# Routing marks made by GpSimd and ScalarE instead of VectorE, a new order on ScalarE and TensorE, and eight pieces of the mix loaded at once

### Which function is being tuned?

```python
h = x + W_out( sigmoid(gate_ssd) * A + sigmoid(gate_attn) * B )   # A, B: SSD and attention, projected
y = h + PEER(RMSNorm(h))

def block(xb):                                    # in peer, a block of 128 tokens
    q = (xb @ w_q).reshape(tb, PEER_HEADS, 2, PEER_D_KEY // 2)
    s = jnp.einsum("thmd,mkd->thmk", q, sub_keys)
    s_top, i_top = lax.top_k(s, K)                # 16 of 128, for each head and half
    cand = (s_top[:, :, 0, :, None] + s_top[:, :, 1, None, :]).reshape(tb, PEER_HEADS, K * K)
    cand_idx = (i_top[:, :, 0, :, None] * PEER_N_KEYS + i_top[:, :, 1, None, :]).reshape(...)
    best, pos = lax.top_k(cand, K)
    expert = jnp.take_along_axis(cand_idx, pos, axis=-1)
    gate = jax.nn.softmax(best, axis=-1)
    ...
```

### What does the change do?

In `route`, for blocks 0 to 8, GpSimd subtracts the slot's position from the list of begins (and the rank), ScalarE turns each difference into a mark by two passes over 128 x 2048 (relu, then relu of 1 - x; abs, then relu of 1 - x), and GpSimd multiplies and folds as before. VectorE makes the marks of the last block alone, and `topf` and the positions get two buffers. ScalarE's order gets the two pairs of passes of block n-1 around the root of block n+2; both halves of the queries now come before the turn of block n-1's results (TensorE) and its copy (ScalarE). `expert_tok` is written at the block's end. In `mix` the first eight pieces are loaded into the eight slices of `mixed`, which are written later, so that none waits for a buffer. The diff, cut to its core:

```diff
+        landed = lambda k: mixed[:, k, :] if k < DC else piece[k % 2][:]
...
                 def load_piece(k):
-                    if k >= 2:
+                    rows = (yn_feat, o_feat)[k // DC][k % DC * P:(k % DC + 1) * P, :]
+                    if k < DC:
+                        sp.dma_start(mixed[:, k, :], rows).then_inc(first_in[k], 16)
+                        return
+                    if k >= DC + 2:
                         sp.wait_ge(src_lo, k - 1)
-                    rows = (yn_feat, o_feat)[k // DC][k % DC * P:(k % DC + 1) * P, :]
                     sp.dma_start(piece[k % 2][:], rows).then_inc(piece_in[k % 2], 16)
...
                 def piece_hi(k):
-                    act.wait_ge(piece_in[k % 2], 16 * (k // 2 + 1))
-                    if k >= DC:
+                    if k < DC:
+                        act.wait_ge(first_in[k], 16)
+                    else:
+                        act.wait_ge(piece_in[k % 2], 16 * ((k - DC) // 2 + 1))
                         act.wait_ge(src_used, k - DC + 1)
-                    nc.scalar.activation(src[0][:, k % DC, :], piece[k % 2][:], ACT.Copy).then_inc(src_hi, 1)
+                    nc.scalar.activation(src[0][:, k % DC, :], landed(k), ACT.Copy).then_inc(src_hi, 1)
...
-                    nc.vector.tensor_tensor(src[1][:, k % DC, :], piece[k % 2][:], src[0][:, k % DC, :].bitcast(F32),
+                    nc.vector.tensor_tensor(src[1][:, k % DC, :], landed(k), src[0][:, k % DC, :].bitcast(F32),
...
-                    pool.wait_ge(marked[1], n + 1)
+                    pool.wait_ge(pos_done, n + 1)
+                    for j, against in enumerate((begins, rank)):
+                        if n:
+                            pool.wait_ge(pick_done[j], n)
+                        nc.gpsimd.tensor_tensor(hit[j][:], against[:].unsqueeze(1).broadcast_to([P, SLOTS, TOPK]),
+                                                place[n % 2][j][:].unsqueeze(2).broadcast_to([P, SLOTS, TOPK]), ALU.subtract).then_inc(apart[j], 1)
                     for j, rows in ((0, slice(0, 8)), (1, slice(8, 16))):
                         pool.wait_ge(marked[j], n + 1)
                         h4 = hit[j].rearrange("p (h s) r -> p h s r", h=PHEADS)
-                        nc.gpsimd.tensor_tensor(h4, h4, topf[:, rows, :].unsqueeze(2).broadcast_to([P, PHEADS, TOPK, TOPK]),
+                        nc.gpsimd.tensor_tensor(h4, h4, topf[n % 2][:, rows, :].unsqueeze(2).broadcast_to([P, PHEADS, TOPK, TOPK]),
                                                 ALU.mult).then_inc(folded[j], 1)
...
+                def marks(n, j):
+
+                    if n == TB - 1:
+                        return
+                    act.wait_ge(apart[j], n + 1)
+                    nc.scalar.activation(hit[j][:], hit[j][:], (ACT.Relu, ACT.Abs)[j]).then_inc(away[j], 1)
+                    act.wait_ge(away[j], n + 1)
+                    nc.scalar.activation(hit[j][:], hit[j][:], ACT.Relu, bias=one[:, 0:1], scale=-1.0).then_inc(marked[j], 1)
...
                 for n in range(TB):
+                    if n:
+                        marks(n - 1, 0)
                     if n + 2 < TB:
                         root(n + 2)
+                    if n:
+                        marks(n - 1, 1)
+                    if n + 2 < TB:
                         scale_rows(n + 2)
                         scale_features(n + 2)
                     gates_of(n)
                     if n + 2 < TB:
                         keep_queries(n + 2, 0)
+                        keep_queries(n + 2, 1)
                     if n:
                         keep_turned(n - 1)
-                    if n + 2 < TB:
-                        keep_queries(n + 2, 1)
                 keep_turned(TB - 1)
...
                         turn_rows(n + 2, 1)
-                        queries(n + 2, 0)
+                        for half in range(2):
+                            queries(n + 2, half)
                     if n:
                         turn(n - 1)
-                    if n + 2 < TB:
-                        queries(n + 2, 1)
                 turn(TB - 1)
...
                     dve.wait_ge(dve_q, n * PER + links[0])
-                    if n:
+                    if n >= 2:
                         for j in range(2):
-                            dve.wait_ge(pick_done[j], n)
-                    if 1 <= n <= GB:
-                        nc.vector.scalar_tensor_tensor(out=expert_tok[:, n - 1, :], in0=pick[1][:], scalar=float(KEYS), in1=pick[0][:],
-                                                       op0=ALU.mult, op1=ALU.add)
-                    nc.vector.tensor_copy(topf[:, 8:16, :], topi[:, 8:16, :])
-                    nc.vector.tensor_copy(topf[:, 0:8, 0:1], topi[:, 0:8, 0:1])
-                    step(nc.vector.scalar_tensor_tensor(out=topf[:, 0:8, 1:TOPK], in0=topi[:, 0:8, 1:TOPK], scalar=1.0,
+                            dve.wait_ge(pick_done[j], n - 1)
+                    top_of, at = topf[n % 2], place[n % 2]
+                    nc.vector.tensor_copy(top_of[:, 8:16, :], topi[:, 8:16, :])
+                    nc.vector.tensor_copy(top_of[:, 0:8, 0:1], topi[:, 0:8, 0:1])
...
-                    nc.vector.tensor_tensor(hit[0][:], begins[:].unsqueeze(1).broadcast_to([P, SLOTS, TOPK]),
-                                            posf[0][:].unsqueeze(2).broadcast_to([P, SLOTS, TOPK]), ALU.is_le).then_inc(marked[0], 1)
-                    for j, (below, of) in enumerate(((16, posf[0]), (40, posi[0]), (56, posi[1]))):
-                        ins = nc.vector.scalar_tensor_tensor(out=posf[1 + j][:], in0=posf[0][:], scalar=float(below), in1=of[:],
+                    for to, below, of in ((at[1], 16, at[0]), (posf[0], 40, posi[0]), (posf[1], 56, posi[1])):
+                        ins = nc.vector.scalar_tensor_tensor(out=to[:], in0=at[0][:], scalar=float(below), in1=of[:],
                                                              op0=ALU.is_lt, op1=ALU.mult)
                     step(ins)
                     settle()
-                    step(nc.vector.tensor_tensor(posf[1][:], posf[1][:], posf[2][:], ALU.max))
+                    step(nc.vector.tensor_tensor(at[1][:], at[1][:], posf[0][:], ALU.max))
                     settle()
-                    nc.vector.tensor_tensor(posf[1][:], posf[1][:], posf[3][:], ALU.max).then_inc(pos_done, 1)
-                    dve.wait_ge(pos_done, n + 1)
-                    nc.vector.tensor_tensor(hit[1][:], rank[:].unsqueeze(1).broadcast_to([P, SLOTS, TOPK]),
-                                            posf[1][:].unsqueeze(2).broadcast_to([P, SLOTS, TOPK]), ALU.is_equal).then_inc(marked[1], 1)
+                    nc.vector.tensor_tensor(at[1][:], at[1][:], posf[1][:], ALU.max).then_inc(pos_done, 1)
+                    if 1 <= n <= GB:
+                        for j in range(2):
+                            dve.wait_ge(pick_done[j], n)
+                        nc.vector.scalar_tensor_tensor(out=expert_tok[:, n - 1, :], in0=pick[1][:], scalar=float(KEYS), in1=pick[0][:],
+                                                       op0=ALU.mult, op1=ALU.add).then_inc(pick_taken, 1)
...
+                    against, op = ((begins, ALU.is_le), (rank, ALU.is_equal))[j]
+                    dve.wait_ge(pos_done, n + 1)
+                    dve.wait_ge(pick_done[j], n)
+                    nc.vector.tensor_tensor(hit[j][:], against[:].unsqueeze(1).broadcast_to([P, SLOTS, TOPK]),
+                                            place[n % 2][j][:].unsqueeze(2).broadcast_to([P, SLOTS, TOPK]), op).then_inc(marked[j], 1)
```

More of the change, by code:

```diff
@@ L1537, in mix @@
         whole = lambda t: t.rearrange("p a b -> p (a b)")
+        first_in = [sem(f"m_first_in{k}") for k in range(DC)]
         piece_in = [sem(f"m_piece_in{b}") for b in range(2)]
@@ L1696, in route @@
         topi = sb("r_topi", [P, 16, TOPK], U32)
-        topf = sb("r_topf", [P, 16, TOPK])
+        topf = [sb(f"r_topf{b}", [P, 16, TOPK]) for b in range(2)]
         cand = sb("r_cand", [P, PHEADS, CANDS])
@@ L1702, in route @@
         posi = [sb(f"r_posi{j}", [P, SLOTS], U32) for j in range(2)]
-        posf = [sb(f"r_posf{j}", [P, SLOTS]) for j in range(4)]
+        place = [[sb(f"r_place{b}{j}", [P, SLOTS]) for j in range(2)] for b in range(2)]
+        posf = [sb(f"r_posf{j}", [P, SLOTS]) for j in range(2)]
         rank, begins = sb("r_rank", [P, TOPK]), sb("r_begins", [P, TOPK])
@@ L1711, in route @@
         g2 = sb("g2", [P, DC])
-        eps = sb("r_eps", [P, 1])
+        eps, one = sb("r_eps", [P, 1]), sb("r_one", [P, 1])
         ms, rt = sb("r_ms", [P, 2]), sb("r_rt", [P, 2])
@@ L1730, in route @@
         dve_q, dve_f, pos_done, gate_done = (sem(f"r_{n}") for n in ("dve_q", "dve_f", "pos_done", "gate_done"))
+        pick_taken = sem("r_pick_taken")
+        apart, away = ([sem(f"r_{n}{j}") for j in range(2)] for n in ("apart", "away"))
         marked, folded, pick_done = ([sem(f"r_{n}{j}") for j in range(2)] for n in ("marked", "folded", "pick_done"))
```

(25 more changed lines are left out.)

### What did one profiled run look like?

The page is one execution under the profiler, slowest core; times in us unless marked ns, Lnnn a source line. Parts: engine busy times, 40 slices in busy tenths (PEclk is TensorE's granted clock), DMA queues, the critical chain, the costliest instruction groups (busy, mean ns, idle before and its releaser), DMA issues. The chain is left out here.

```text
span 4969.2 us, 67121 instructions
## 1 busy us (share of the span) xinstructions
PE 4480.4 (90%) x22876; PEld 3654.2 (74%) x22876; DVE 3526.3 (71%) x7392; ACT 1506.4 (30%) x2678; POOL 2052.4 (41%) x1766
## 2 busy tenths in 40 slices
PE   7999999377699979888389599999999999999999
PEld 6888889244344458666377489999989899889888
DVE  3000000587578633299999599999999999999999
ACT  3111110266467622122188222222222222222221
POOL 4122210220245411044476455555555555555554
PEclk9999999689799989999699799999999999999999
DMA  4222221200412053211057999999999899999998
GB/s 133 85 85 85 83 75 45 65 27 22 180 50 71 20 190 108 88 39 39 28 144 213 357 336 338 331 338 339 336 327 338 322 336 341 330 337 336 328 336 295
DMA packets 377689, 978.57 MB, mean 197 GB/s; under 512 B 31128, under 2 KB 157240, under 8 KB 377400
## 3 DMA queue, kind: packets, MB, share of 16 engines
q0 software_dynamic: 156416, 575.12, 31.6%
q1 hardware_dynamic: 204176, 391.02, 23.2%
q10 hardware_dynamic: 16976, 11.01, 0.7%
HBM read 858.96 MB, written 116.75 MB: 196 GB/s over the span
## 5 line engine op out<-in xcount | busy, mean ns | idle before, releaser
L2501 PE MATMUL e_ph<-e_x,e_u 128*128 128x384 f32 x6144 | 1210.2, 339 | 29.7 <-DVE e_x L2566 15.9
L2501 PEld LDWEIGHTS e_ph<-e_x,e_u 128*128 128x128 f32 x6144 | 1099.0, 189 | 99.8 <-POOL e_u L2474 17.1
L2523 PE MATMUL e_po<-e_v,e_w 128*128 128x512 f32 x3840 | 990.0, 393 | 51.0 <-DVE e_v L2599 40.1
L2523 PEld LDWEIGHTS e_po<-e_v,e_w 128*128 128x128 f32 x3840 | 711.9, 188 | 168.3 <-DVE e_v L2599 40.4
L2481 POOL DMA_INDIRECT e_row<-in_v_exp,expert_tok x512 | 604.7, 1181 | 485.1 <-DVE e_tok L2626 434.5
L2481 POOL DMA_INDIRECT e_row<-in_u_rows,expert_tok x512 | 595.7, 1164 | 498.6 <-DVE e_row L2615 449.2
L321 PE MATMUL proj_acc<-xn,w_tile 128*128 128x512 f32 (+1 forms) x3456 | 678.5, 358 | 4.8 <-POOL w_tile L349 4.8
L2626 DVE SCALAR_TENSOR_TENSOR e_tok<-e_row,e_slot,e_tok 128x1024 f32<-128x1024 f32 x512 | 651.4, 1277 | 9.6 <-DMA e_tok<-h_tok_dram 9.6
L321 PEld LDWEIGHTS proj_acc<-xn,w_tile 128*128 128x128 f32 x3456 | 575.6, 188 | 107.5 <-POOL w_tile L349 5.0
L2615 DVE SCALAR_TENSOR_TENSOR e_row<-e_row,e_tok 128x1024 f32<-128x1024 f32 x512 | 619.9, 1216 | 1.0 <-DMA e_row<-in_u_rows,expert_tok 1.0
L2446 ACT ACTIVATE e_w<-e_act 128x384 fp32r<-128x384 f32 x256 | 134.7, 526 | 1253.2 <-DVE e_act L2580 1253.2
(11 more groups left out here) (327 smaller groups left out, 6225.4 us busy)
## 6 DMA issues: line engine op xcount, KB each, us to landing
e_u_raw<-in_u_exp SPq DMA_DIRECT2D x128, 512.0 KB, 6.8
e_v_raw<-in_v_exp SPq DMA_DIRECT2D x128, 512.0 KB
e_g<-gates_dram SPq DMA_DIRECT2D x128, 384.0 KB, 6.7
gates_dram<-g_out SPq DMA_DIRECT2D x5, 8192.0 KB, 30.4
feat_dram<-proj_out POOLq DMA_DIRECT2D x50, 640.0 KB, 5.7
w_raw<-in_w_feat SPq DMA_DIRECT2D x50, 512.0 KB, 5.3
raw<-feat_dram SPq DMA_DIRECT2D x22, 640.0 KB, 5.8
mx_gate<-feat_dram SPq DMA_DIRECT2D x16, 640.0 KB, 4.0
```

Source lines behind the costliest of these rows:

```text
L2501: ins = nc.tensor.matmul(ph[q % 2][:, 0:tn], u[b][j][:, kk, :], xs[m][:, kk, t0:t0 + tn], start=(i == 0), stop=(i == 3 * DC - 1))
L2523: ins = nc.tensor.matmul(out, w[b][j][:, blk * P:(blk + 1) * P], v[2 * odd + b][m][:, half * HALF:(half + 1) * HALF], start=(n == 0 and (f ...
```

### What were the times without the change?

| | us |
|---|---|
| time, median of 3 runs (4960.63 to 4979.0) | 4972.12 |
| the profiled execution's own time | 4970.86 |
| its span | 4969.2 |
| TensorE busy, of the span | 4480.4 (90%) |
| VectorE busy | 3526.3 (71%) |
| GpSimd busy | 2052.4 (41%) |
| ScalarE busy | 1506.4 (30%) |

### Did it help?

Slower: a run takes 0.92% more time than it did.

| | before | after |
|---|---|---|
| time, median (4 runs each) | 4968.07 us | 5015.38 us |
| range | 4960.63 to 4979.0 | 5008.51 to 5018.65 |
| ratio, 95% interval | | 1.0092 [1.0069, 1.0115] |
| profiled execution's own time / span | 4970.86 / 4969.2 | 5014.92 / 5012.5 |

The account below looks back on a forecast made before the run. The prediction took the loop of ScalarE and TensorE to bound the routing's seven blocks, and VectorE its last ones. 4972 + 40 (loop) - 9 (end) - 8 (mix) gave about 4995 us, 8 in 10 between 4965 and 5018.

Parts of the forecast that it names:

- The loop's term: Routing, ScalarE and TensorE waiting for each other: four passes make the block 44 us; seven blocks 305 against 265, 40 us lost.
- The end: Routing's last blocks, without a root, follow VectorE: two blocks without marks give back 9 us.
- The way to the other side: Routing: VectorE sets the block, passes fit its waits, nine blocks lose 4.6 us each; about 4923 us; over 0.5% faster: 0.13.
- The mix: In the mix, first pieces wait on ScalarE, which waits for loads held back by two buffers; 8 us saved.
- a base that was too high: Whole kernel before the change: the forecast's sum started from 4972 us.

### Why was the prediction right in direction and short by half?

**The main cause is the place of four new ScalarE passes, with a second limit of about the same length behind them.** ScalarE and TensorE wait for each other in a fixed order, root, row scaling, turn, adding-up, features, queries, copies, and that loop alone took 36.3 us of a block that averaged 37.9 us. The change put two passes before the root and two behind it, 7.7 us a block in which TensorE has almost nothing to do (around the root at 2193.44 us of the changed kernel it was busy for 1.1 of them). Four passes over a scratch tile in the same places of the old kernel, and nothing else, made it 45.9 us slower (5016.76 against 4970.88 us) with blocks of 45 us. The forecast named this mechanism, and it holds: the passes were estimated at 1.9 us and took 1.90 and 2.00 us. But with the passes moved to where ScalarE only waits, and all else kept, the kernel still took 5013.31 us: GpSimd's work, mostly by lengthening VectorE's small operations, then held the block at 46 us.

**The loop's term was 40 us and measured 49.6 us.** The forecast added 7.7 us of passes and half a microsecond for the turn moved behind both queries to a loop of 36.3 us and called the sum 44 us, though these add up to 44.5; the measured blocks are 45.4 to 46.6 us, and 38.9 us for the first, which has one pair. Step by step, the old block of 36.3 us beside the one of 45.4 us: root to row scaling 2.98 and 6.48 us, row scaling to the first features 1.90 and 2.34, first to second features 14.17 and 15.06, features to the first query copy 8.64 both, first to second query copy 8.16 both, from there to the root 0.50 and 4.72. The passes, with the copy that now stands before the root and less a wait that they cover, make 7.7 of the 9.05 us; the other 1.3 is TensorE being slower. TensorE's timeline in the changed kernel, two blocks, shows waits of 6 us before the turn and an adding-up of 15.84 and 14.83 us that took 13.90 us in the old block of 36.3 us (the last line, from the kernel before):

```profile
2154.70 1.12 PE L1917 MATMUL r_turn<-ident,r_hn 128*128 128x128 f32 x4 [6.37 <-ACT r_hn L1837]
2155.61 15.84 PE L1905 MATMUL r_acc<-wo,xn 128*128 128x512 f32 x32
...
2201.11 1.12 PE L1917 MATMUL r_turn<-ident,r_hn 128*128 128x128 f32 x4 [6.10 <-ACT r_hn L1837]
2202.02 14.83 PE L1905 MATMUL r_acc<-wo,xn 128*128 128x512 f32 x32
...
2198.90 13.90 PE L1875 MATMUL r_acc<-wo,xn 128*128 128x512 f32 x32
```

Busy times by stretch (length, then each engine's busy us with counts, then the granted clock PEclk) in the changed kernel, the waits, and the two halves of the adding-up behind them:

```profile
2142.00:2156.00 14.00, 5.14 (x43) 4.63 (x43) 9.10 (x64) 12.00 (x11) 8.56 (x4) 0.64 0.04 16
2156.00:2164.00 8.00, 8.00 (x16) 3.26 (x15) 8.00 (x16) 1.00 (x4) 7.77 (x5) 0.78 0.31 103
2164.00:2172.00 8.00, 7.88 (x22) 3.53 (x20) 7.83 (x66) 0.08 (x1) 2.27 (x3) 1.00 0.00 1
```

and in the kernel before, the same part of a block:

```profile
2194.00:2199.00 5.00, 2.65 (x37) 2.49 (x38) 2.71 (x18) 4.09 (x6) 4.69 (x5) 1.00 0.01 3
2199.00:2207.00 8.00, 8.00 (x20) 3.51 (x19) 7.92 (x57) 1.14 (x4) 0.12 (x1) 1.00 0.18 66
```

The granted clock falls to a mean of 0.64 around the two waits, part of that time at 1.2 GHz (0.50 from 2149 to 2156 us), still has a mean of 0.78 in the first half of the adding-up, and is at 2.4 GHz (1.00) in the second. The Trainium skill ("TensorE: Matmul & The Clock Gate", Part 1) has the clock at one of these two rates, the lower one after idling; this trace agrees. The forecast priced the waits and not what TensorE does after them. It also took the old average with VectorE's delays in it for the base; those 1.5 us a block vanished, as its count of 305 us for the seven new blocks assumed.

**The end was to give back 9 us and cost 6.2 us instead; here the step itself failed.** It held that VectorE, which the last blocks follow, loses the two marks of two blocks there, and counted nothing else. It did lose them. But GpSimd's folds now run while VectorE forms candidates, and VectorE's operations wait for GpSimd's to end. After the last root `r_cand` rose from 0.277 to 1.975 us (six of them, 10.2 us), `r_gate` from 0.82 to 1.40, the cast to `topf` from 0.22 to 0.84 and the bit masks from 0.22 to 0.39: 15 us together, about the difference between -9 and +6 (no exact sum, as VectorE stands at another point of its block at the last root). The two groups of `r_cand`, of the kernel before and of the changed one:

```profile
L2041 DVE TENSOR_TENSOR r_cand<-r_top 128x128 f32<-128x128 f32 x6 | 1.7, 277 | 0.0
...
L2070 DVE TENSOR_TENSOR r_cand<-r_top 128x128 f32<-128x128 f32 x6 | 11.8, 1975 | 0.0
```

With GpSimd's multiplications and folds left out in blocks 4 to 8, `r_cand` was back at 0.275 us and the end at 101.8 us, 7.6 us below the 109.4 us of the kernel before: most of the 9 us that the forecast expected.

**The way to the other side, VectorE setting the block, did not come about.** In the changed kernel VectorE waits 3.6 us a block for ScalarE's root (14.5 us in four). But its relief was an illusion even so: a block of 46.0 us less that wait is 42.4 us. The old VectorE program, in the kernel with scratch passes, needs 37.3 us: blocks of 45.4 us less a wait of 8.1 us. It got 5 us longer, not 4.6 us shorter. So moving the passes into ScalarE's wait gave nothing in the total (5013.31 us): a second limit of about the same length stood behind the first. Only with the passes out of the loop and the folds out of VectorE's way did a block go back to 36.7 us; this was the last block of the loop, the only one that no longer came behind a block with folds.

**The mix was right.** Forecast 8 us; the second tile starts 10.4 us earlier, and the kernel with this part alone is 11.2 us faster (4959.71 against 4970.88 us).

The 20 us between 4995 and 5015.38 us are thus mainly the end (15 us) and the loop (10 us), less 2 us for the mix and 4 us for a base that was too high. The measured time lies just inside the stated range, which ended at 5018 us, and it does so with the end's term wrong in sign.

### What carries over to other kernels?

Before work is taken off the busiest engine, find the loop of engines that wait for each other and see where the substitute stands in it: an engine busy a third of the time can have no free place at the point where it is put. Price GpSimd's work at what it does to VectorE's small operations, in the phase in which it will then run, and not only at its own length. And where one wait is moved away, work out the next limit first; here it was as long as the first.

### What did the runs show of the hardware?

GpSimd's elementwise operations hold up some of VectorE's for their whole length: a 128 x 128 maximum of 0.29 us (`r_place`) took 4.49 us beside a GpSimd multiplication of 4.57 us, while MAX8 and the index searches kept their times (0.28 us, 0.29 us). The Trainium skill ("SBUF — State Buffer", section "SBUF: two separate sides") describes an exclusive lock on a shared pair of ports, taken by a GpSimd operation and by VectorE operations with two SBUF inputs or in a two-port mode; the traces agree. What was not expected is how much the moment decides: before the change the same folds ran beside VectorE's searches and cost it no more than about 1 us a block (`r_cand` 0.28 us, `gate_tok` 1.11 us); behind ScalarE's passes they met its sums and copies and cost it 7 us and more.

A difference of 128 x 2048 with both inputs repeated took GpSimd 3.67 to 3.71 us, its multiplication of the same size 4.52 us.
